# Norms, first products and last products at every step boundary done by row tile

## What was changed

The norm runs by row tile: VectorE scales row tile 0 of the next step (both row tiles after the feed-forward on the context) already between the additions; TensorE transposes row tile 0, starts products on its 128 token columns, and transposes row tile 1 behind them. In a feed-forward the first two f-tiles' up products are split into products of 128 columns; in the mixers the first tiles are. The last three f-tiles' down products, not the last two, go by quarter. `spin` is gone. The copies of the transposed quarters go on ScalarE and VectorE in the order of the row tiles. Squares of the last quarter come after the first copy.

```diff
+    def scale_next(dve, at, q):
+        then = next_step(at)
+        if then["kind"] == "final":
+            return
+        if at["kind"] == "ffn" and at["n"] == CTX_FFN:
+            if q < TT:
+                scale_rows(dve, then, q)
+        elif q == 2:
+            scale_rows(dve, then, 0)
...
-    def norm_pe(pe, at, k=0):
+    def norm_pe(pe, at, t, k=0):
         n = at["norm"] + k
-        for q, (t, h, _) in enumerate(QUARTERS):
+        for q in (2 * t, 2 * t + 1):
             pe.wait_ge(xn_ready, NQ * n + q + 1)
...
-            if q == 1:
-                spin(pe, 7)
...
     def ffn_pe(pe, at):
+        def up_products(i, a, b, row=None):
+            f = f0 + i
+            w_u, w_l = blocks(gu_hi[:, f % GU_SLOTS, :]), blocks(gu_lo[:, f % GU_SLOTS, :])
             for side in range(2):
-                dst = ps[:, 4 + i % UPB, side * T:(side + 1) * T]
+                dst = ps[:, 4 + i % UPB, side * T + a:side * T + b]
                 for k in range(KD):
                     m = side * KD + k
...
-                    nc.tensor.matmul(dst, w_u[:, m, :], h_hi[:, k, :], start=(k == 0), stop=False)
-                    nc.tensor.matmul(dst, w_u[:, m, :], h_lo[:, k, :], start=False, stop=False)
-                    ins = nc.tensor.matmul(dst, w_l[:, m, :], h_hi[:, k, :], start=False, stop=(k == KD - 1))
+                    nc.tensor.matmul(dst, w_u[:, m, :], h_hi[:, k, a:b], start=(k == 0), stop=False)
+                    nc.tensor.matmul(dst, w_u[:, m, :], h_lo[:, k, a:b], start=False, stop=False)
+                    ins = nc.tensor.matmul(dst, w_l[:, m, :], h_hi[:, k, a:b], start=False, stop=(k == KD - 1))
...
+        norm_pe(pe, at, 0)
+        up_free(0)
+        up_products(0, 0, P, row=0)
+        norm_pe(pe, at, 1)
+        up_free(1)
+        up_products(1, 0, P)
+        up_products(0, P, T, row=1).then_inc(up_done, 1)
+        up_products(1, P, T).then_inc(up_done, 1)
...
+        a, b, c = NFT - 3, NFT - 2, NFT - 1
+        for q in range(2):
+            quarter(a, q, False, False)
+            quarter(b, q, False, False)
+        for q in range(2):
+            quarter(c, q, False, True).then_inc(tail_done, 1)
+        for q in range(2, NQ):
+            quarter(a, q, False, False)
+            quarter(b, q, False, False)
+            ins = quarter(c, q, False, True)
```

More of the change, by code:

```diff
@@ L303, in next_row_sp, with square_act @@
         row_load(sp, [a for a in PLACES if (a["kind"], a["n"]) == ROWED[n]][0])
-    def norm_act(act, at, k=0, src=x_sb):
[L307 to L326, removed]
+    def square_act(act, at, q, k=0, src=x_sb):
+        n = at["norm"] + k
+        t, h, cols = QUARTERS[q]
+        if src is not x_sb:
+            if at["kind"] == "ffn":
+                act.wait_ge(ctx_loaded, 16)
+                act.wait_ge(x_ready, NQ * at["update"])
+            else:
+                act.wait_ge(ctx_ready, q + 1)
+                if at["update"]:
+                    act.wait_ge(x_ready, NQ * at["update"])
+        elif at["update"]:
+            act.wait_ge(x_ready, NQ * (at["update"] - 1) + q + 1)
+        else:
+            act.wait_ge(x_loaded, 16)
+        if n:
+            act.wait_ge(turned, NQ * n)
+        nc.scalar.activation(xn[:, t, cols], src[:, t, cols], ACT.Square, scale=float(D) ** -0.5,
+                             accum_out=sumsq[:, q:q + 1]).then_inc(sumsq_ready, 1)
+    def norm_act(act, at, k=0, src=x_sb):
+        for q in range(NQ):
+            square_act(act, at, q, k, src)
     def inv_sqrt(pool, dst, src, factor, eps):
@@ L349, in scale_dve, with early_rows, scale_rows, norm_dve @@
         ins.then_inc(xn_ready, 1)
-    def norm_row_dve(dve, at):
-        dve.wait_ge(row_loaded, 16 * (row_use(at) + 1))
+    def early_rows(at):
+        if at["kind"] == "ffn" and at["n"] in (0, CTX_FFN):
+            return ()
+        return (0, 1) if at["kind"] == "ffn" and at["n"] == CTX_FFN + 1 else (0,)
+    def scale_rows(dve, at, t, src=x_sb):
+        row = (at["kind"], at["n"]) in ROWED
+        if row:
+            dve.wait_ge(row_loaded, 16 * (row_use(at) + 1))
+        dve.wait_ge(rstd_ready, TT * at["norm"] + t + 1)
+        for h in range(2):
+            scale_dve(2 * t + h, src, row)
+    def scale_next(dve, at, q):
[7 more added lines that the diff above has]
+            scale_rows(dve, then, 0)
+    def norm_dve(dve, at, after, src=x_sb):
         for t in range(TT):
[L355 to L359, removed]
+            if t not in early_rows(at):
+                scale_rows(dve, at, t, src)
+            after(t)
+    HT = {"ffn": 2, "gdn": 2, "sb": 2, "dsa": 2, "ctx": 0, "even": 2 + NQ, "sgu": 2, "final": 0}
     def h_before(at):
@@ L365, in shifted_before, with wait_h @@
     def shifted_before(at):
-        return 2 * sum((a["kind"], a["n"]) in GATES for a in PLACES[:PLACES.index(at)])
+        return 2 * sum(NORMS[a["kind"]] > 0 for a in PLACES[:PLACES.index(at)] if not (a["kind"] == "ffn" and a["n"] < 8))
+    def wait_h(pe, at, t):
+        pe.wait_ge(hT_ready, h_before(at) + t + 1)
+        pe.wait_ge(h_shifted, shifted_before(at) + t + 1)
     def turned_ps(q):
@@ L378, in modulated, with modulate_dve, ctx_norm_dve @@
         return to, turned_ps(q)[:, c, :], scale[:, i:i + 1], shift[:, i:i + 1]
-    def norm_modulate_dve(dve, at, scale, shift, k=0, src=x_sb, dst=None, quarters=(0, 1, 2, 3)):
-        n = at["norm"] + k
+    def modulate_dve(dve, at, q, scale, shift, k=0, dst=None):
+        dve.wait_ge(turned, NQ * (at["norm"] + k) + q + 1)
+        for c in range(4):
+            to, block_, a, b = modulated(q, c, scale, shift, dst)
+            ins = nc.vector.tensor_scalar(to, block_, a, b, ALU.mult, ALU.add)
+        ins.then_inc(hT_ready, 1)
+    def ctx_norm_dve(dve, at, scale, shift, dst):
         for t in range(TT):
-            dve.wait_ge(rstd_ready, TT * n + t + 1)
+            dve.wait_ge(rstd_ready, TT * (at["norm"] + 1) + t + 1)
             for h in range(2):
[L386 to L392, removed]
+                scale_dve(2 * t + h, x_ctx)
+        for q in range(NQ):
+            modulate_dve(dve, at, q, scale, shift, 1, dst)
     def quarter_modulate_act(act, at, q, scale, shift, dst=None):
@@ L400, in quarter_modulate_act, with quarter_copy, norm_copy_act, norm_copy_dve @@
         ins.then_inc(h_shifted, 1)
-    def norm_copy(eng, at, half):
-        for q, (t, h, _) in enumerate(QUARTERS):
[L405 to L411, removed]
-    def norm_pe(pe, at, k=0):
+    def quarter_copy(eng, at, q):
+        t, h, _ = QUARTERS[q]
+        eng.wait_ge(turned, NQ * at["norm"] + q + 1)
+        dst = hT[:, 4 * h:4 * h + 4, t * P:(t + 1) * P]
+        if h:
+            nc.vector.tensor_copy(dst, turned_ps(q)).then_inc(hT_ready, 1)
+        else:
+            nc.scalar.activation(dst, turned_ps(q), ACT.Copy).then_inc(h_shifted, 1)
+    def norm_copy_act(act, at):
+        for q in range(NQ - 1):
+            square_act(act, at, q)
+        quarter_copy(act, at, 0)
+        square_act(act, at, NQ - 1)
+        quarter_copy(act, at, 2)
+    def norm_copy_dve(dve, at):
+        norm_dve(dve, at, lambda t: quarter_copy(dve, at, 2 * t + 1))
+    def norm_pe(pe, at, t, k=0):
         n = at["norm"] + k
-        for q, (t, h, _) in enumerate(QUARTERS):
+        for q in (2 * t, 2 * t + 1):
             pe.wait_ge(xn_ready, NQ * n + q + 1)
             for c in range(4):
-                col = (4 * h + c) * P
+                col = (4 * (q % 2) + c) * P
                 ins = nc.tensor.transpose(ps[:, 4 + q, c * P:(c + 1) * P], xn[:, t, col:col + P], ident)
             ins.then_inc(turned, 1)
-            if q == 1:
-                spin(pe, 7)
-    def spin(pe, bank):
-        for c in range(8):
-            nc.tensor.matmul(ps[:, bank, (c % 4) * P:(c % 4 + 1) * P], ident, col(C_ONES), start=True, stop=True)
     def ffn_weights(n):
@@ L562, in up @@
                 pe.wait_ge(act_done, count(f - UPB + 1, it, step))
+        def up_products(i, a, b, row=None):
+            f = f0 + i
             w_u, w_l = blocks(gu_hi[:, f % GU_SLOTS, :]), blocks(gu_lo[:, f % GU_SLOTS, :])
             for side in range(2):
-                dst = ps[:, 4 + i % UPB, side * T:(side + 1) * T]
+                dst = ps[:, 4 + i % UPB, side * T + a:side * T + b]
                 for k in range(KD):
                     m = side * KD + k
-                    if i == 0 and side == 0 and k % 4 == 0:
-                        pe.wait_ge(h_split, NQ * at["ffn"] + NQ - 1 + k // 4)
-                    nc.tensor.matmul(dst, w_u[:, m, :], h_hi[:, k, :], start=(k == 0), stop=False)
-                    nc.tensor.matmul(dst, w_u[:, m, :], h_lo[:, k, :], start=False, stop=False)
-                    ins = nc.tensor.matmul(dst, w_l[:, m, :], h_hi[:, k, :], start=False, stop=(k == KD - 1))
-            ins.then_inc(up_done, 1)
+                    if row is not None and side == 0 and k % 4 == 0:
+                        pe.wait_ge(h_split, NQ * at["ffn"] + 2 * row + 1 + k // 4)
```

(171 more changed lines are left out.)

24 lines of the change are left out of this document (7 added, 17 removed).

## The computation

```python
def first_block(...):                     # four layers
    for i in range(DEPTH):
        x = x + 0.5 * swiglu(rmsnorm(x, ffn1_norm[i]), ffn1_w_gu[i], ffn1_w_down[i])
        h = rmsnorm(x, mix_norm[i])
        m = ...                           # gated delta rule, stick-breaking or sparse attention
        x = x + m
        x = x + 0.5 * swiglu(rmsnorm(x, ffn2_norm[i]), ffn2_w_gu[i], ffn2_w_down[i])

def modulate(x, g, shift, scale):         # second transformer
    return rms_norm(x, g) * (1.0 + scale) + shift

def macaron_half_ffn(x, g, shift, scale, gate, w_in, w_out):
    return x + 0.5 * gate * swiglu_2(modulate(x, g, shift, scale), w_in, w_out)
```

## The kernel as it stood

| what | value |
|---|---|
| median of 3 runs | 3950.04 us |
| profiled execution, its own time | 3948.77 us |
| its span | 3946.8 us |
| mean granted TensorE clock | 0.984 of full speed |
| PE busy | 3787.2 us (96%) |
| PE weight loads | 3394.2 us (86%) |
| VectorE busy | 2262.5 us (57%) |
| ScalarE busy | 1286.1 us (33%) |
| share of the chain that ended last | PE 93%, DVE 3%, ACT 1%, issue 1%, DMA 1% |

### Profiler output for the unedited kernel

How to read it: one execution, slowest core, us unless ns; L and a number is a source line. 1 busy time by engine, 2 the same in 40 slices (tenths; PEclk the granted TensorE clock), 3 DMA queues, 4 the chain that set the end, 5 groups by cost and what they waited for, 6 DMA issues and landing times.

```text
span 3946.8 us, 59688 instructions
## 1 busy us (share of the span) xinstructions
PE 3787.2 (96%) x24380; PEld 3394.2 (86%) x24380; DVE 2262.5 (57%) x3345; ACT 1286.1 (33%) x1760; POOL 257.5 (7%) x322
## 2 busy tenths in 40 slices
PE   6998999999999999999998998999999999999999
PEld 6987889998799985999987798998989599998598
DVE  5754568781477765787745477555533555551255
ACT  3322133331333334333322233434311343431143
POOL 0000300000000001000002200000000200000000
PEclk9999999999999999999998999999999999999999
DMA  7651066674376743666721265563512255463443
GB/s 255 229 166 62 30 218 235 210 240 133 131 241 212 240 169 123 240 234 219 233 90 68 74 221 187 183 211 133 200 61 75 88 185 197 153 199 120 154 168 106
DMA packets 453525, 660.42 MB, mean 167 GB/s; under 512 B 15288, under 2 KB 385299, under 8 KB 452904
## 3 DMA queue, kind: packets, MB, share of 16 engines
q1 hardware_dynamic: 432280, 579.48, 43.0%
q0 software_dynamic: 21072, 78.56, 6.1%
HBM read 656.94 MB, written 2.00 MB: 167 GB/s over the span
## 4 chain that ended last, share of the span: by engine, by line
PE 93%; DVE 3%; ACT 1%; issue 1%; DMA 1%; SPq 0%; POOL 0%; POOLq 0%; ACTq 0%; DVEq 0%
PE ps L570 14%; PE ps L572 14%; PE ps L571 14%; PE ps L588 6%; PE ps L589 6%; PE ps L590 6%; PE ps L949 4%; PE ps L779 4%; PE ps L2571 3%; PE ps L972 2%; PE ps L428 1%; PE ps L1127 1%; PE ps L2289 1%; PE ps L1478 1%; PE ps L2292 1%; PE ps L1049 1%
## 5 line engine op out<-in xcount | busy, mean ns | idle before, releaser
L570 PE MATMUL ps<-parts 128*128 128x256 f32 x4576 | 1303.1, 285 | 6.4 <-DVE parts L689 6.4
L571 PE MATMUL ps<-parts 128*128 128x256 f32 x4576 | 1295.6, 283 | 0.0
L572 PE MATMUL ps<-parts 128*128 128x256 f32 x4576 | 1295.5, 283 | 0.0
L570 PEld LDWEIGHTS ps<-parts 128*128 128x128 f32 x4576 | 877.7, 192 | 13.4 <-issue 7.2
L571 PEld LDWEIGHTS ps<-parts 128*128 128x128 f32 x4576 | 877.8, 192 | 6.2
L572 PEld LDWEIGHTS ps<-parts 128*128 128x128 f32 x4576 | 877.7, 192 | 0.0
L512 DVE TENSOR_TENSOR parts<-ring,parts 128x2048 fp32r<-128x2048 f32 x286 | 654.8, 2292 | 226.7 <-ACT parts L501 225.3
L638 ACT ACTIVATE silu<-ps 128x256 f32<-128x256 f32 x286 | 109.9, 384 | 1494.7 <-PE ps L572 1494.7
L501 ACT ACTIVATE parts<-ring 128x2048 fp32r<-128x2048 f32 x286 | 545.2, 1909 | 48.1 <-DMA ring<-in_ffn_w_out 43.1
L694 DVE TENSOR_TENSOR silu<-silu,ps 128x256 f32<-128x256 f32 x286 | 119.7, 418 | 603.3 <-ACT silu L638 603.3
L588 PE MATMUL ps<-parts 128*128 128x512 f32 x1144 | 449.3, 393 | 0.0
(11 more groups left out here) (422 smaller groups left out, 3919.3 us busy)
## 6 DMA issues: line engine op xcount, KB each, us to landing
ring<-in_ffn_w_gu SPq DMA_DIRECT2D x176, 1024.0 KB
ring<-in_ffn_w_in SPq DMA_DIRECT2D x110, 1024.0 KB
ring<-in_ffn_w_down SPq DMA_DIRECT2D x88, 1024.0 KB
ring<-in_ffn_w_out SPq DMA_DIRECT2D x55, 1024.0 KB
ring<-in_gdn_w_in SPq DMA_DIRECT2D x32, 1024.0 KB
arena<-in_w_mod POOLq DMA_DIRECT2D x24, 1024.0 KB, 5.6
xn<-in_w_mod POOLq DMA_DIRECT2D x24, 1024.0 KB, 5.6
arena<-in_w_mod POOLq DMA_DIRECT2D x48, 512.0 KB, 8.8
```

The costliest lines, as they stand in the source:

```text
L570: nc.tensor.matmul(dst, w_u[:, m, :], h_hi[:, k, :], start=(k == 0), stop=False)
L571: nc.tensor.matmul(dst, w_u[:, m, :], h_lo[:, k, :], start=False, stop=False)
L572: ins = nc.tensor.matmul(dst, w_l[:, m, :], h_hi[:, k, :], start=False, stop=(k == KD - 1))
```

## Timing with the edit

Slower: a run takes 3.5% more time than it did.

The change made the kernel slower: 4087.07 us, the median of 4 runs (4065.89 to 4119.63), against 3948.04 us for the kernel before (four runs: the three at the top and one more). The ratio is 1.0354, with a 95% interval of 1.0317 to 1.0392. The runs spread more than those of before, and the granted clock of TensorE goes with them: 0.974 in the fastest, 0.970 in the two between, 0.965 in the slowest. The profiled execution is the slowest, 4119.63 us.

What follows compares the result with a forecast made beforehand. TensorE, busy 96% of the span, was taken to set the time. 3950 us plus 130 for split products minus 74 saved at boundaries gave 4006, stated as 4010 with small new waits; range 3950 to 4265 us.

Steps and rivals of the forecast that it cites:

- The pace of a pair: First two f-tiles' up products: 192 of 128 columns at 0.112 us replace 96 at 0.12, costing 10 us a feed-forward.
- The cost and gain at a boundary where the clock holds: At each of 13 feed-forwards: the split costs 10 us; exposed boundary time falls from 7 to 3.3 us, saving 3.7.
- The mixers: At the boundaries of 6 mixers: 4 to 5 us saved each, with nearly nothing paid for halving columns.
- a sum of paces with nothing for the clock: Whole kernel: 3950 + 130 - 74 = 4006 us, stated as 4010 with small new waits.
- the upper bound: Whole kernel: range top of 4265 us, set by short pairs at 0.207 us, which give about 4245.
- The forecast's slower case: Split up products: pairs at 0.207 us cost 28 us a feed-forward, about 4245 us in all; called nearly as likely.
- The way to a faster kernel: Split up products: load hides to about 0.06 us a pair, split free, 3876 us; chance of over 0.2% faster 0.20.

## Looking back

### Why the forecast had the direction right and the size wrong

The forecast was 4010 us, 60 us slower; 139 us slower was measured. **The main cause of the slowdown is the split of the first 96 up products of each feed-forward into 192 of 128 columns, which costs twice: by the pace of its pairs (a weight load and a product), and by TensorE's clock, which stands at half through many of them.** With these products whole again and all else of the change kept, the kernel took 3957.8 us, against 4087.1.

Four kernels part the two costs; fillers are the products on constants, whose results nobody reads, that the kernel before ran at a boundary. Whole products with fillers took 3941.6 us, whole ones without 3957.8, split ones with fillers 4030.0, and split ones without, which is the change, 4087.1. Split products cost 88 us where fillers hold the clock, and 129 us where they do not, both net of what the earlier start saves; dropping the fillers costs 16 us before whole products and 57 us before split ones. (The two kernels with fillers are not quite alike: in the first model's eight feed-forwards the one with whole products runs sixteen fillers each, the split one eight.)

**The pace of a pair: right.** The forecast took 0.112 us for a 128-column pair, from plain float32 instructions, against 0.12 for 256 columns, and so 10 us a feed-forward. The trace shows a median of 112 ns, and 120; with the split alone put into the kernel before, the feed-forwards that kept the clock took 9.3 to 9.9 us more. The forecast's reason, that the weight load sets this floor, is supported but not shown alone: 64, 128 and 256 columns took 112, 112 and 120 ns, so a fixed cost of the pair does, and the load is the part of a pair that does not shrink. The Trainium skill, in "TensorE: Matmul & The Clock Gate", section "LDWEIGHTS (loading the stationary operand)", gives the time of a load as its columns divided by 1.2, in ns, which makes an estimate of 107 ns for 128 columns. The 112 ns between pairs are near it; the trace lists a single load as 192 ns (median), since neighbouring loads and products overlap. Its section "Back-to-back issue gap" gives about 81 ns a product for 128 columns in a stream of such pairs; here, with float32r, it is 112, and the measurement decides.

**The cost and gain at a boundary where the clock holds: right.** The forecast had 10 us for the split less 3.7 us saved, 6.3 us a feed-forward. The four of the first model where the clock held in the changed kernel cost some 6 us more each. The norm of row tile 1 was hidden as meant: the wait for scaled rows is gone there.

**The mixers: too hopeful.** The forecast gave them 4 to 5 us each, 27 in all. They gained 10 us together: up to 3.9 us each where they gained, nothing in one, and a loss of 3.6 us in the second gated delta mixer, with 10 us more at half clock than before. Why the others fell short was not measured apart.

**The step that failed: a sum of paces with nothing for the clock.** It ended in "4006 us; with small new waits I say 4010", and the fillers went into it only as 3.6 us of useless work to be saved. Where the clock was held, by fillers or by 256-column pairs, the kernel took 4030.0 and 4042.0 us; most of the 20 us between the forecast and 4030.0 is the mixers' 17. The other 57 us, up to 4087.1, is the clock: its mean is 0.970 in the two middle executions of the changed kernel, against 0.984 with fillers. In the profiled execution, where it was worst, the trace lists three falls of 41.0 us, each of which cost its feed-forward about 19 us; and the start of the first feed-forward stayed at the low level 44 us longer, which cost about 22 us. The mean granted clock of the four executions differs (0.965 to 0.974), and the time with it, from 4119.6 to 4065.9 us. That 4087 lies inside the stated range is luck: the upper bound came from the slower pace of a pair, which did not occur at full clock.

**What makes a fall, and what makes it long.** Neither idle time nor narrow products alone account for the falls. At the first model's boundaries of the changed kernel TensorE is idle for 1.1 us, then 128-column pairs run, and 2 to 3 us into them the clock fell, in three of seven. With the same idle time and 256 columns in each pair it did not fall there, and with fillers in the idle time and 128-column pairs it did not either; in both the mean clock was 0.983 or more. With the split alone added to the kernel before, the falls came in exactly the five feed-forwards with 1.1 to 1.9 us of idle time before the first pair, and the kernel took 4174.6 us. Longer idle time starts a fall by itself: without fillers but with whole products, where TensorE idled for up to 2.8 us between the transposes in the first model, the clock halved at the 12 feed-forwards behind the first.

The width decides how long a fall may last. 256-column products raised the clock nearly always within 10 us. 128-column pairs could keep it down for 41 us, until 2 to 3 us after the last of them. They did not always: in the second model of the changed kernel four falls, behind 2.3 to 3.6 us of idle time, ended after 10 to 14 us in the midst of such pairs, and why is not shown. The Trainium skill, in "TensorE: Matmul & The Clock Gate", section "What's actually happening", says that the throttled state is the default and that activity releases it. The trace agrees where 2.8 us of idle time started falls, and shows beside it TensorE read as 100% busy through 41 us at half clock. What the chip measures there is not shown by these runs.

**The rivals.** The forecast's slower case, a pair at 0.207 us as for 16 columns, did not occur at full clock; the 0.21 us that appeared is the half clock. Pairs of 64 columns took 0.112 us too, so being short is not what makes a pair slow, and what made those of 16 columns slow stays open. The way to a faster kernel, a load hidden down to 0.06 us, did not occur at any width.

### What to carry to other kernels

Before products are halved along the streamed side to start them earlier, take the distance between starts of neighbouring pairs from the trace: if it barely exceeds the fixed cost of a pair (0.112 us here, of 0.12), each half costs as much as the whole. Products whose results nobody reads may be what holds the clock: taking them out belongs in the sum with a term of its own, half of the time that the clock could stand at half, and with what follows them, since wide products mostly ended a fall in 3 to 10 us and narrow ones could stretch it to 41. Read the granted clock beside the busy share, which showed 96% before and after.

### What the runs showed of the hardware that was not expected

A float32r pair of load and product takes 112 ns for 64 or 128 streamed columns and 120 for 256 at the full clock, and 213 ns at half clock whatever the columns (64, 128 or 256).

The clock can fall while TensorE has work without a gap: with 64-column pairs it fell at 13 of 13 feed-forwards, for 27 to 44 us, though fillers ran ahead of them, at one place 4 us into the pairs with no idle time before them, and the kernel took 4254 us. With 128 columns behind the same fillers it held in all but one, and with 256 columns it held in the first model even behind 1.1 us of idle time.

Extra work made a kernel faster twice: eight fillers a feed-forward by 57 us, and doubled columns by 45 us.
